# A hybrid decoder block on eight cores: order of the units, column strips, and the recurrence as a tree

### What does this kernel compute?

```python
h = rmsnorm(x, norm_mix)
q, kc, vc, ksl, vsl, kwn, vwn, ng, u, ga, gb = split(h @ w_in)       # 1024 -> 3352 columns
k_cmp = rope(compress(kc)); v_cmp = compress(vc)                      # gelu MLP on blocks of 32
y_a = nsa_attention(rope(q), k_cmp, v_cmp, rope(ksl), vsl, rope(kwn), vwn, sigmoid(ng))
y_b = s5_layer(u)       # 32 groups x 64 complex states: x_t = A x_(t-1) + B u_t, y = Re(C x) + D u; gelu, GLU
x = x + (sigmoid(ga) * (y_a @ w_pa) + sigmoid(gb) * (y_b @ w_pb)) @ w_out
gate, val = split(causal_dwconv(rmsnorm(x, norm_ffn) @ w_up))         # 1024 -> 2 x 2816
x = x + (silu(gate) * val) @ w_down
out = rmsnorm(x, norm_final)
```

### What does the change do?

Wide units come first, then queries, compression and gates 0 to 7; gates 8 to 15 come behind attention. All narrow products, compression, output and up products go in two strips of 64 weight columns over 66 columns instead of one product over 128. The recurrence has no phase tables: the chunk sums are merged by a tree of six levels on VectorE with powers of A; the own tokens get sums over the last 8 tokens by TensorE from shifted copies of u (through a scratch in HBM), and then the state of 8 tokens before is added block after block. GpSimd keeps four memsets. Parts of the rotary tables, of the compression inputs and of the value scaling move from VectorE to ScalarE; the sum of squares moves from GpSimd to TensorE. The buffer map is new: 11 weight slots from the start instead of 6, 38 at last instead of 23, the added ones freed by semaphores of their stage.

```diff
-UNITS = ["U0", "U1", "U2", "G0", "G1", "U3", "G2", "G3", "KC", "G4", "G5", "VC",
...
-         "Q0", "Q1", "Q2", "Q3", "G8", "G9", "G10", "G11", "G12", "G13", "G14", "G15", "GLU0", "GLU1"]
+WIDE = ["U0", "U1", "U2", "U3", "KC", "VC", "KSL", "KWN", "V0", "V1"]
+UNITS = WIDE + [f"Q{r}" for r in range(REP)] + [f"W1{x}{m}" for x in "KV" for m in range(4)]
+UNITS += [f"G{j}" for j in range(2 * KT)] + ["GLU0", "GLU1"]
...
-        spans = [(RAW + 4 * K * i, 0) for i in range(RAWS)]
-        free2, free3 = INDEX["V1"] + 1, INDEX["M7"] + 1
...
+        V1_, SSM_, PV_ = done("V1"), done("G7"), done("G15")
+        spans = [(RAW + 4 * K * i, 0, None) for i in range((208 * K - RAW) // (4 * K))]
+        spans += [(WH + 4 * K * i, V1_, None) for i in range(2 * WRING)]
+        spans += [(H + 4 * K * i, SSM_ + 0.1, (tr_mm, 8)) for i in range(4)]
+        spans += [(H + 16 * K + 4 * K * i, SSM_ + 0.2, (own_mm, 4)) for i in range(4)]
+        spans += [(UC + 4 * K * i, SSM_ + 0.3, (own_mm, 4)) for i in range(4)]
+        spans += [(ZC + 4 * K * i, SSM_ + 0.4, (tree_ok, 1)) for i in range(2)]
+        spans += [(XO + 4 * K * i, SSM_ + 0.5, (y_mm, 1)) for i in range(3)]
+        spans += [(X + 4 * K * i, SSM_ + 0.6, (pv_mm, 4)) for i in range(4)]
...
             def narrow(name, out, x_, n=KT, first=0, step=NQ, at=0):
                 w = unit(name)
                 for k in range(n):
-                    ins = M.matmul(out, w[:, first + k], x_[:, step * k + at:step * k + at + P],
-                                   start=(k == 0), stop=(k == n - 1))
+                    for cols in COLS:
+                        ins = M.matmul(out[cols, 0:NQ], w[:, first + k, cols], x_[:, step * k + at:step * k + at + NQ],
+                                       start=(k == 0), stop=(k == n - 1), skip_group_check=True)
                 return ins
...
-                    ins = M.matmul(out, w[:, k], x_[:, NQ * k:NQ * k + P], start=(k == 0), stop=(k == KT - 1))
+                    for cols in COLS:
+                        ins = M.matmul(out[cols, 0:NQ], w[:, k, cols], x_[:, NQ * k:NQ * k + NQ], start=(k == 0),
+                                       stop=(k == KT - 1), skip_group_check=True)
...
+            def merge(right, left, by, tmp):
+                _, _, a_, n = right.shape
+                shape = [P, a_, n]
+                t, u = (tmp[:, 2 * a_ * n * i:2 * a_ * n * i + 2 * a_ * n].rearrange("p (a b c) -> p a b c", a=2, b=a_)
+                        for i in range(2))
+                re, less, im = (by[:, i].unsqueeze(2).to_broadcast(shape) for i in range(3))
+                ti(t[:, 0], left[:, 0], re, ALU.mult)
+                ti(t[:, 1], left[:, 1], re, ALU.mult)
+                ti(u[:, 0], left[:, 1], less, ALU.mult)
+                tt(u[:, 1], left[:, 0], im, ALU.mult)
+                tt(right, right, t, ALU.add)
+                tt(right, right, u, ALU.add)
...
+            def next_block(b):
+                merge(xo[:, :, :, TC * b:TC * b + TC], xo[:, :, :, TC * b - TC:TC * b], mul[:, 0], tmpa)
...
             for s in range(4 * NT):
                 scaled(s)
-                if s == 1:
-                    chunk_states()
-                if s + 2 < 4 * NT:
+                if 1 <= s and s + 2 < 4 * NT:
                     maximum(s + 2)
                 if s == 0:
-                    chunk_input()
-                if 2 <= s < 5:
-                    own_input(s - 2)
-                if 6 <= s < 8:
-                    own_states(s - 6)
-                if 8 <= s < 11:
-                    states_back(s - 8)
+                    first_block()
+                elif s < TC + 1:
+                    next_block(s)
...
```

More of the change, by code:

```diff
@@ L52 @@
 OT = T - NCH * TC
-OS = OT + 1
+UW = OT + TC
+LEVELS = 6
 NP = G // 2
@@ L162, in build @@
         wl = at("wl", [P, WRING, KT, P], F32R, WH + 4 * K * WRING)
[L163 to L167, removed]
+        UC = WH + 8 * K * WRING
+        uc = at("uc", [P, G, NCH], F32, UC)
+        UO = UC + 7 * K
+        sq = at("sq", [P, 4, T], F32, UO)
+        uo = at("uo", [P, G * UW], F32, UO)
+        ZC = UO + 10 * K
+        nrm = at("nrm", [P, 2, T], F32, ZC)
+        mask32 = at("mask32", [QT, NT, T], F32, ZC)
+        flatv = at("flatv", [P, 16, NKV, NCMP], F32, ZC)
+        zc = at("zc", [P, 2, NP, NCH], F32, ZC)
+        XO = ZC + 8 * K
+        uraw = at("uraw", [P, NI, TC, NC], F32, XO)
+        xo = at("xo", [P, 2, NP, OT], F32, XO)
+        TMP = XO + 9 * K
+        rt = at("rt", [P, 2, T], F32, TMP)
+        tmpt = at("tmpt", [P, HP * P], F32, TMP)
+        tmpa = at("tmpa", [P, 1024], F32, TMP)
+        tmpo = at("tmpo", [P, 2, 2, NP, TC], F32, TMP)
+        at_ = [TMP + 4 * K]
         def put(name, shape, dt=F32):
@@ new lines, in build @@
+        cosq, sinq = put("cosq", [P, NQ]), put("sinq", [P, NQ])
+        cosc, sinc = put("cosc", [P, NCMP]), put("sinc", [P, NCMP])
+        mul = put("mul", [P, LEVELS, 3, NP])
+        TRIG = at_[0]
+        cosT, sinT = put("cosT", [P, T]), put("sinT", [P, T])
+        REST = at_[0]
+        rs, acc = put("rs", [P, T]), put("acc", [P, T])
+        sm = put("sm", [P, 24, NP])
+        pw = put("pw", [P, 2, TC + 1, NP])
+        maskb = put("maskb", [QT, NT, T], BF16)
+        krot = put("krot", [P, 2, T])
@@ L243, in build @@
+        vst = put("vst", [P, NQT, VN])
+        pre = put("pre", [P, PRE["btr"][0]])
+        RAW = at_[0]
+        at_[0] = TRIG
+        yg, yb = put("yg", [P, NI * OT]), put("yb", [P, NI * NQ])
+        sgl = put("sgl", [P, NI, NQ])
+        assert at_[0] <= REST
+        at_[0] = REST
+        mt, mg = put("mt", [P, 2, 4 * NQ]), put("mg", [P, KT * NQ])
+        x1, h2, sq2 = put("x1", [P, KT, NQ]), put("h2", [P, KT * NQ]), put("sq2", [P, KT, NQ])
         raw = put("raw", [P, 2, 4, NQ])
@@ L288, in build @@
[L288 to L297, removed]
+        ps_in, pre_in, gmix_in, cst_in, late_in, pos_in, mask_in = (sem(n) for n in (
+            "ps_in", "pre_in", "gmix_in", "cst_in", "late_in", "pos_in", "mask_in"))
@@ L353, in load @@
             def load(n):
-                s, _, freed, split = place[n]
+                s, use, freed, split = place[n]
                 if split is not None:
                     sp.wait_ge(w_lo, split + 1)
+                elif use == 1 and spans[s][2] is not None:
+                    sp.wait_ge(*spans[s][2])
                 elif freed > 0:
@@ L364, in _ @@
                     load(0)
-            for n in range(1, NU):
+            for n in range(1, U_AFTER):
+                load(n)
+            sp.wait_ge(uown_ok, NI)
+            sp.wait_ge(uz_ok, 1)
+            for g8 in range(8):
+                sp.dma_start(uo_scr[:, :, g8, :], uown[GH * g8:GH * g8 + GH]).then_inc(uo_put, 16)
+            sp.wait_ge(u_put, 16 * NI)
+            for m in range(TC):
+                sp.dma_start(uc[GH * m:GH * m + GH],
+                             u_scr.rearrange("(g h) j c -> h j g c", h=GH)[:, TC - 1 - m, :, 0:NCH]).then_inc(u_get, 16)
+            sp.wait_ge(uo_put, 16 * 8)
+            for m in range(TC):
+                sp.dma_start(uo[GH * m:GH * m + GH, 0:G * UW - TC],
+                             uo_scr.rearrange("h i g t -> h (i g t)")[:, TC - m:G * UW - m]).then_inc(uo_get, 16)
+            for n in range(U_AFTER, NU):
                 load(n)
@@ L512, in u_store @@
                 a.dma_start(u_scr[P * i:P * i + P], uraw[:, i]).then_inc(u_put, 16)
-            def gates(n):
-                a.wait_ge(w_done, done(f"G{4 * n + 3}"))
-                A.activation(graw[:, 4 * n:4 * n + 4, :], quarters(GATE_BANK[n]), ACT.Sigmoid).then_inc(g_out, 1)
+            hi(3)
+            a.wait_ge(rst_mm, 1)
+            a.dma_start(mask32[:], mask_d).then_inc(mask_in, 16)
+            hi(4)
+            u_store(0)
+            u_store(1)
+            hi(5)
+            u_store(2)
@@ new lines, in _, with blocks @@
+            a.wait_ge(half_ok, 1)
+            A.activation(cosq[:], cosT[:, Q0:T], ACT.Copy).then_inc(half_ok, 1)
+            A.activation(cosc[:], cosT[:, 31::16], ACT.Copy).then_inc(half_ok, 1)
+            hi(6)
+            u_store(3)
+            a.wait_ge(mask_in, 16)
+            A.activation(maskb[:], mask32[:], ACT.Copy).then_inc(mask_ok, 1)
+            A.activation(identb[:], c("ident"), ACT.Copy).then_inc(mask_ok, 1)
+            hi(7)
+            def blocks(n):
+                if n == 0:
+                    a.wait_ge(pre_in, 16)
+                else:
+                    a.wait_ge(mask_ok, 1)
+                a.wait_ge(x2_ok, n + 1)
+                enc, dst = pr("pev" if n else "pek"), (flatk, flatv)[n]
+                for j in range(16):
+                    ins = A.activation(dst[:, j], x2[:, n, :, 2 * j:2 * j + 16 * (NCMP - 1) + 1:16], ACT.Identity,
+                                       bias=enc[:, j:j + 1])
+                ins.then_inc(fl_ok, 1)
@@ new lines, in keys @@
+            def keys(b):
+                a.wait_ge(w_done, done("KWN" if b else "KSL"))
```

(224 more changed lines are left out.)

778 lines of the change are left out of this document (220 added, 558 removed).

### What does the profiler show before the change?

The page is one execution under the profiler, slowest core; times in us unless marked ns, Lnnn a source line. Parts: engine busy times, 40 slices in busy tenths (PEclk is TensorE's granted clock), DMA queues, the critical chain, the costliest instruction groups (busy, mean ns, idle before and its releaser), DMA issues.

```text
span 372.3 us, 6992 instructions; the slowest of 8 cores (367.2 to 372.3 us)
## 1 busy us (share of the span) xinstructions
PE 324.6 (87%) x2951; PEld 284.1 (76%) x2951; DVE 213.6 (57%) x471; ACT 79.0 (21%) x147; POOL 102.0 (27%) x114
## 2 busy tenths in 40 slices
PE   0787899996979859892999499999999999999893
PEld 0476888984879856782466458989999999999892
DVE  2763989886269995879537971021255435434205
ACT  5752070203320217412313014200010000000100
POOL 1711510008867898967000800000000000000000
PEclk9999899996999987997569759999999999999998
DMA  8996354699291693330011101379999999999600
GB/s 198 323 322 199 133 189 147 214 201 219 67 276 69 223 350 161 114 113 0 3 53 60 58 0 58 113 256 316 324 313 341 337 318 321 332 343 324 270 4 30
DMA packets 23938, 71.58 MB, mean 192 GB/s; under 512 B 6411, under 2 KB 6795, under 8 KB 23779
## 3 DMA queue, kind: packets, MB, share of 16 engines
q1 hardware_dynamic: 18432, 66.33, 54.3%
q10 hardware_dynamic: 5475, 4.81, 6.0%
HBM read 69.82 MB, written 1.31 MB: 191 GB/s over the span
## 4 chain that ended last, share of the span: by engine, by line
PE 60%; POOL 13%; DVE 12%; DMA 8%; issue 3%; SPq 1%; ACT 1%; DVEq 0%; POOLq 0%
PE bank L970 25%; PE bank L700 11%; DMA w<-in_wst 8%; PE bank L996 6%; POOL otab L378 4%; POOL tmpp L378 4%; PE bank L891 3%; PE bank L672 3%; PE bank L673 3%; PE bank L674 3%; PE bank L883 2%; PE bank L720 2%; DVE tmpv L1017 2%; DVE diag L1396 2%; POOL otab L405 2%
## 5 line engine op out<-in xcount | busy, mean ns | idle before, releaser
L970 PE MATMUL bank<-h,w 128*128 128x128 f32 x704 | 79.3, 275 | 0.4 <-DVE h L1457 0.4
L970 PEld LDWEIGHTS bank<-h,w 128*128 128x128 f32 x704 | 78.8, 192 | 0.6 <-DVE h L1457 0.6
L700 PEld LDWEIGHTS bank<-hn,w 128*128 128x128 f32 x320 | 41.0, 206 | 5.1 <-DVE hn L1084 3.4
L700 PE MATMUL bank<-hn,w 128*128 128x128 f32 x320 | 41.7, 291 | 3.0 <-DVE hn L1084 3.0
L672 PE MATMUL bank<-hh,wh 128*128 128x512 f32 x64 | 28.1, 440 | 12.3 <-DVE wl L1043 9.5
L883 PE MATMUL bank<-diag,prob 88*128 88x88 f32 x96 | 16.0, 325 | 12.2 <-DVE diag L1396 12.2
L672 PEld LDWEIGHTS bank<-hh,wh 128*128 128x128 f32 x64 | 12.9, 201 | 17.6 <-DVE wl L1043 9.5
L673 PE MATMUL bank<-hl,wh 128*128 128x512 f32 x64 | 26.2, 410 | 0.0
L674 PE MATMUL bank<-hh,wl 128*128 128x512 f32 x64 | 26.2, 409 | 0.0
L883 PEld LDWEIGHTS bank<-diag,prob 88*128 88x128 f32 x96 | 15.0, 237 | 13.7 <-DVE diag L1396 13.6
L1476 DVE TENSOR_TENSOR raw<-bank,nt 128x264 f32<-128x264 f32 x11 | 4.8, 433 | 35.6 <-PE bank L970 35.5
(11 more groups left out here) (261 smaller groups left out, 571.2 us busy)
## 6 DMA issues: line engine op xcount, KB each, us to landing
w<-in_wst SPq DMA_DIRECT2D x122, 512.0 KB, 13.3
x<-in_xT SPq DMA_DIRECT2D x4, 512.0 KB, 9.5
pre<-in_pre ACTq DMA_DIRECT2D x1, 1546.0 KB, 14.5
u_scr<-uraw ACTq DMA_DIRECT2D x4, 256.0 KB, 2.2
uin<-u_scr ACTq DMA_DIRECT2D x8, 110.0 KB, 11.7
mask<-in_mask ACTq DMA_DIRECT2D x1, 528.0 KB
cst<-in_cst ACTq DMA_DIRECT2D x1, 359.5 KB, 9.2
rt<-in_pos ACTq DMA_DIRECT2D x1, 256.0 KB, 16.7
```

The costliest lines, as they stand in the source:

```text
L700: ins = M.matmul(out, w[:, first + k], x_[:, step * k + at:step * k + at + P], start=(k == 0), stop=(k == n - 1))
L970: ins = M.matmul(out, w[:, k], x_[:, NQ * k:NQ * k + P], start=(k == 0), stop=(k == KT - 1))
```

### How long did it take before?

| | us |
|---|---|
| time, median of 2 runs | 378.12 (372.08 to 384.17) |
| the profiled execution's own time | 374.07 |
| its span, slowest core | 372.3 (all cores 367.2 to 372.3) |
| TensorE busy | 324.6 (87%) |
| VectorE busy | 213.6 (57%) |
| GpSimd busy | 102.0 (27%) |
| ScalarE busy | 79.0 (21%) |
| bytes moved by DMA | 71.58 MB |
| chain that ended last | TensorE 60%, GpSimd 13%, VectorE 12%, DMA 8% |

### What was expected?

Bounds were taken as the recurrence and a slowed TensorE before attention's end, then TensorE, with the weight queue also limiting the new tail. Attention's end at 210 plus a 107 us tail plus about 2 gave 319 us, 8 in 10 within 304 to 338.

### What happened to the run time?

New time over old: 0.9585, so faster.

The changed kernel takes 358.16 us (median of 12 runs, 354.09 to 366.93); the kernel before took 372.73 us beside it (10 runs). The ratio is 0.9585, 95% interval 0.9548 to 0.9622: 4% faster, where 319 us was forecast.

The account below looks back on a forecast made before the run.

Parts of the forecast that it names:

- The tail: From the end of attention to the end: both limits, TensorE and weight queue, give near 107 us, 36 less.
- TensorE's part: Behind attention: strips at 0.119 us and eight gate units moved there bring it from 143 us to about 100.
- 95 us and 10 for the end: Weight queue behind attention: some 61 remaining units take 95 us, the last unit and the final norm 10.
- The front: Everything up to the end of attention: wide units, the stage behind them and attention end near 210 us, not 229.
- The wide units: Start of the kernel: ten units take about 110 us of TensorE, some 10.5 us each; the last ends near 127.
- The stage behind them: Queries, compression, gates, tables and sums after the wide units: some 35 us, limited partly by VectorE's tables.
- Attention: At full clock TensorE needs about 35 us and VectorE about as much: 48 us with waits.
- The feared other side: Attention: VectorE starves TensorE between softmax steps, clock stays at 0.53, attention ends near 275 us: 384 us in all.
- expected to give 44 us: Strips at 0.119 us a block take some 37 us from the up products and 7 from the output projection.

### Why was the prediction wrong?

The forecast was 319 us, by an end of attention near 210 us and a tail (all that follows) of 107 us; measured were 358.16 us, 209.9 us and 146.7 us.

**The tail failed, and it alone made the miss.** The step was: strips (two products over 64 weight columns each, instead of one over 128) at 0.119 us a block bring TensorE's part to about 100 us, so that this and the weight queue (1.56 us a unit; its terms, 95 us and 10 for the end, make 105) are the only limits. The work was sized well: with the late weight units cut to an eighth of their bytes, and every instruction kept, the tail took 96 us on a core at full clock and 109 us on one at 0.81. The weights came nearly on time too, the last near 310 us where 305 was implied. Missing was a third limit, the arrival of TensorE's own instructions, which the sum put at nothing. Two strips need twice the instructions per weight, TensorE uses up 256 of them in 4.0 us at full clock and 4.6 us at the lower one, and beside a full weight queue the next 256 need 7.1 us. So a unit of the up products took 1.78 us while weights came, about what it took before the change (1.8 us). Thirteen pauses of 1.2 to 3.5 us make 32 us of the tail in the chain. This is the main cause: the traffic taken away made the kernel 43 us faster (315.56 us) and took the pauses out, and four strips instead of two, with the same bytes, made it 29 us slower (387.31 us).

The rate of the strips came from a stretch in which it could hardly show this, the down products before. Only their first 6 us ran beside the full queue, and there the chain has its one pause, which was read past; for the rest the weights lay ready and the queue moved 40 GB/s:

```profile
342.81 4.69 PE bank L996 x155
347.50 1.07 issue
348.57 15.78 PE bank L996 x533
```

**The clock took some 6 to 7 us more.** The kernel before held 1.00 in the up products; the strips ran at 0.75 to 0.91, by core, between 210 and 310 us. On the three cores at 0.91 the tail took 139 to 141 us, on the two at 0.75 and 0.77 it took 145 and 146 us. While weights come, the pauses hide most of the clock: the faster core needs 3.96 us for 128 records and pauses for 3.06, the slower one 4.60 and 2.47. Without the traffic nothing hides it, and there the tails of 96 and 109 us at 1.00 and 0.81 stand 13 us apart.

**The front, all up to the end of attention, was right only as a sum.** The wide units ended at 92 us and not 127: their products follow each other every 0.23 us, though each is recorded as 0.39 us long, and the busy times of the three product lines, which overlap, had been added as if they didn't (the three lines in eight units give 9.8 us a unit even so, and the sum had 110 us for ten). The stage behind them took 56 us and not 35: four pauses of the same kind make 9.1 us of it, and the tree ahead of the first softmax step 10.3 us. Attention took 62 us and not 48: full clock was assumed, 0.64 was granted, and eight turning products took 1.64 to 2.01 us and not 0.86. TensorE had been busy 12.44 of 20 us just before, in the stretch in which the clock fell to 0.75 and then to 0.57. The sum of squares, now on TensorE, put 12 us into the first wide unit and wasn't in the sum at all. That these misses cancel to 210 us is luck.

**The feared other side, VectorE starving TensorE, came in a mild form.** The forecast had put attention's end near 275 us for this case. It ended near 210 us, but with most of the tree and the merges left out it ended near 195 us (medians over the cores), with the clock back at 0.91 to 1.00 between 170 and 194 us on seven of eight cores. The kernel then took 347.22 us and not less, as one core kept a clock of 0.60 there and ended attention at 203.5 us.

**Where the 4% come from:** the front is 19 us shorter on the slowest core (14 us by the median of the cores), the tail 4 us longer (2 us shorter by the median). In the trace before, the chain runs for 51 us through GpSimd's phase tables and products; GpSimd has almost nothing to do now. This share is read from the two traces, not from a run that undoes it. The strips, expected to give 44 us in the output and up products, give some 10 us: with one product of 66 columns in these two steps, the cores at full clock ended at 363 us (median), with strips at 353 us.

### What carries over to other kernels?

Count instructions per byte as well as products per block: where a change doubles them in a stretch that streams weights, compare the time that 256 instructions take (here 4.6 us) with the time between pauses in the trace (7.1 us), and take a rate only from a stretch under the same traffic. A pause that nothing released, after the same number of records each time, is instructions coming late; cutting the bytes and keeping the instructions shows it in one run. Price a change over all cores and not by the slowest alone: here one core at a low clock hid some 8 of the 15 us that an edit gave the median core. Busy times of lines that interleave in a pipeline are not added; the spacing of records in the chain is the rate.

### What did the runs show of the hardware?

- In the up products a block of instructions came every 7.1 us beside 327 GB/s (two strips), and every 3.6 us when the weights had all come (four strips). The pause stands after 256 instructions, and the queue's packets are 16 KB. The Trainium skill, "Runtime: NRT & Kernel Launch", section "Instruction fetch mechanics", says that instructions are refilled in 16 KiB blocks of 256, and the trace agrees. It calls the cost of crossing a block "mostly hidden"; here it was 32 us of a tail of 147, and the measurement decides.
- One float32 product with 128 weight columns takes 0.225 us whether it streams 66 or 128 columns. Two strips of 64 take 0.119 us with 64 columns, and about 0.22 us with 128. The Trainium skill, "TensorEngine Tiling (Array Packing)", section "Theoretical Speedup", gives tiling up to twice the speed for a dimension of 64 or less; two strips of 64 columns show nearly that against one product of 128, 0.119 against 0.225 us a block.
- TensorE's granted clock differed between cores of one execution: 1.00 beside 0.50 (one product of 66 columns, busy all the time on both), and 1.00 beside 0.81 with 128 columns. Without most of the tree TensorE was busy all the time from 170 to 194 us on all eight cores, and stood at 0.91 to 1.00 on seven and at 0.60 on one.
